# Last expert of a mixture layer: scatter by tokens onto transposed x rows kept in four PSUM banks, with the gate row applied to y

**Profile.** How to read it: one execution, slowest core, us unless ns; L and a number is a source line. 1 busy time by engine, 2 the same in 40 slices (tenths; PEclk the granted TensorE clock), 3 DMA queues, 4 the chain that set the end, 5 groups by cost and what they waited for, 6 DMA issues and landing times.

```text
span 1808.9 us, 26420 instructions
## 1 busy us (share of the span) xinstructions
PE 1726.8 (95%) x9882; PEld 1466.5 (81%) x9882; DVE 1082.7 (60%) x1448; ACT 834.7 (46%) x1097; POOL 23.0 (1%) x46
## 2 busy tenths in 40 slices
PE   6899899999989999999989989997999999999997
PEld 4788678888878887788778779996888888888885
DVE  2646446345534333333455657664798998898896
ACT  3512553222224332122343354343777777777773
POOL 0000000000000000000000000000000000000000
PEclk7899999999999999999989999996999999999998
DMA  8564202333224326632537404543898998998884
GB/s 308 181 227 166 91 2 93 94 93 93 94 70 140 93 75 192 197 93 67 188 130 250 158 6 144 183 147 104 281 364 324 349 345 321 348 340 321 340 329 161
DMA packets 209173, 339.18 MB, mean 188 GB/s; under 512 B 13728, under 2 KB 152504, under 8 KB 202944
## 3 DMA queue, kind: packets, MB, share of 16 engines
q1 hardware_dynamic: 201392, 295.24, 47.8%
q0 software_dynamic: 5920, 42.47, 6.4%
q10 hardware_dynamic: 1776, 0.27, 0.1%
HBM read 336.89 MB, written 1.05 MB: 187 GB/s over the span
## 4 chain that ended last, share of the span: by engine, by line
PE 91%; DVE 5%; ACT 3%; issue 1%; DMA 0%; SPq 0%; DVEq 0%; ACTq 0%
PE psA L595 67%; PE psB L595 20%; PE psB L725 1%; DVE wlo L1492 1%; ACT whi L1192 1%; PE psA L1066 1%; ACT L1192 0%; DVE tmp L1492 0%; PE psB L1043 0%; DMA xrows<-ctx 0%; DVE elo L1492 0%; DVE hf L1589 0%; PE psA L645 0%; PE psB L678 0%; DVE moe L1492 0%
## 5 line engine op out<-in xcount | busy, mean ns | idle before, releaser
L1192 ACT ACTIVATE whi<-raw 128x1024 fp32r<-128x1024 f32 x212 | 213.0, 1052 | 623.0 <-PE psA L595 566.1
L1492 DVE TENSOR_TENSOR wlo<-raw,whi 128x1024 fp32r<-128x1024 f32 x212 | 250.1, 1222 | 382.9 <-ACT whi L1192 382.2
L1492 DVE TENSOR_TENSOR elo<-eraw,ehi 128x896 fp32r<-128x896 f32 (+2 forms) x384 | 396.0, 1088 | 54.2 <-ACT ehi L1192 53.6
L1192 ACT ACTIVATE ehi<-eraw 128x896 fp32r<-128x896 f32 (+2 forms) x384 | 342.6, 945 | 120.1 <-PE psA L595 68.9
L595 PE MATMUL psA<-hhi,whi 128*128 128x512 f32 (+1 forms) x864 | 311.1, 360 | 4.9 <-DVE hlo L1603 2.9
L595 PE MATMUL psA<-hlo,whi 128*128 128x512 f32 (+1 forms) x864 | 310.0, 359 | 0.0
L595 PE MATMUL psA<-hhi,wlo 128*128 128x512 f32 (+1 forms) x864 | 309.9, 359 | 0.0
L595 PE MATMUL psA<-ehi,ghi 128*128 128x512 f32 (+1 forms) x512 | 188.5, 368 | 2.4 <-issue 2.4
L595 PE MATMUL psA<-elo,ghi 128*128 128x512 f32 (+1 forms) x512 | 189.1, 369 | 0.0
L595 PE MATMUL psA<-ehi,glo 128*128 128x512 f32 (+1 forms) x512 | 188.7, 369 | 0.0
L595 PEld LDWEIGHTS psA<-hhi,whi 128*128 128x128 f32 x864 | 163.9, 190 | 29.9 <-issue 3.2
(11 more groups left out here) (252 smaller groups left out, 2441.5 us busy)
## 6 DMA issues: line engine op xcount, KB each, us to landing
eraw<-moe_w SPq DMA_DIRECT2D x256, 448.0 KB, 5.1
raw<-w_in SPq DMA_DIRECT2D x104, 512.0 KB, 4.7
eraw<-moe_w SPq DMA_DIRECT2D x96, 512.0 KB, 5.9
raw<-ffn_w SPq DMA_DIRECT2D x60, 512.0 KB, 4.4
modmix<-w_mod POOLq DMA_DIRECT2D x24, 1024.0 KB, 5.7
modffn<-w_mod POOLq DMA_DIRECT2D x16, 1024.0 KB, 6.4
modfirst<-w_mod SPq DMA_DIRECT2D x8, 1024.0 KB, 16.7
raw<-w_branch SPq DMA_DIRECT2D x16, 512.0 KB, 4.3
```

Of the source, the lines that this page charges most:

```text
L1192: return nc.scalar.activation(out, in_, func, **k)
L1492: return V.tensor_tensor(out, a, b, op)
```

**Timings so far.**

| what | value |
|---|---|
| time, median of 3 runs | 1805.23 us (1805.21, 1805.23, 1810.78) |
| profiled execution, its own time | 1810.73 us |
| its span | 1808.9 us |
| TensorE busy (matmul) | 1726.8 us, 95% |
| VectorE busy | 1082.7 us, 60% |
| ScalarE busy | 834.7 us, 46% |
| granted TensorE clock, mean of the span | 0.966 |
| granted clock 1560 to 1770 us | 1.00 |
| granted clock 1770 to 1797 us | 0.97 |
| granted clock 1797 to 1809 us | 0.50 |

**Reference program.**

```python
def swiglu(h, w1, w3, w2):
    return (jax.nn.silu(h @ w1) * (h @ w3)) @ w2

def moe_swiglu(h, router_w, router_b, w1, w3, w2):
    logits = (h @ router_w + router_b).astype(jnp.float32)
    top_v, top_i = lax.top_k(logits, TOP_K)
    p = jax.nn.softmax(top_v, axis=-1)
    combine = jnp.sum(jax.nn.one_hot(top_i, N_EXPERTS, dtype=jnp.float32) * p[..., None], axis=-2)
    out = combine[..., 0:1].astype(h.dtype) * swiglu(h, w1[0], w3[0], w2[0])
    for e in range(1, N_EXPERTS):
        out = out + combine[..., e:e + 1].astype(h.dtype) * swiglu(h, w1[e], w3[e], w2[e])
    return out
...
        x = x + g1_l * m_l
        h_l = rms_norm(x, g_norm2[layer]) * (1.0 + sc2_l) + sh2_l
        x = x + g2_l * channel_mixer(h_l, layer, ffn_w1, ffn_w3, ffn_w2, router_w, router_b, moe_w1, moe_w3, moe_w2)
```

**Modification.** In expert 7 alone: the additions of expert 6 to `moe` being done, VectorE applies the gate to `xT` at the third down unit. After down unit `j` = 3 TensorE spreads the gate column over all partitions (8 float32 matmuls with the identity into `psB[:, 0:2]`), which ScalarE copies to `g2row`. After `j` = 5 it turns `xT` back into rows (16 float32 matmuls with the identity) into the four banks of `psA`, which stay open for accumulation. When y is complete, VectorE multiplies it by the token weight and by `g2row` in two halves; ScalarE and VectorE split each half; the scatter is 8 matmuls of 512 columns, with `sca` as the weights and y as the moving side, that add onto the four banks. ScalarE copies the banks of the first 128 tokens, VectorE those of the other 128, and four stores take the place of two. The diff, with the context cut:

```diff
@@ -227,6 +227,8 @@
         grow = at("grow", [P, D], F32, region2 + 4 * 7168)
+        g2row = at("g2row", [P, D], F32, region2 + 4 * 7168)
+        weighted = at("weighted", [P, D], F32, region2)
         combB = at("combB", [P, NEXP, SEQ], F32, region2 + 4 * 2048)
@@ -311,6 +313,9 @@
         out_turned = sem("out_turned")
+        out_first = sem("out_first")
+        weighted_ready = sem("weighted_ready")
+        g2_placed = sem("g2_placed")
         squares = sem("squares")
@@ -359,7 +364,6 @@
         up_taken = [sem(f"up_taken{k}") for k in range(3)]
-        down_ready = [sem(f"down_ready{k}") for k in range(3)]
         down_taken = [sem(f"down_taken{k}") for k in range(3)]
@@ -378,7 +382,7 @@
         tok_lo = sem("tok_lo")
-        pos_spread = sem("pos_spread")
+        rows_spread = sem("rows_spread")
         pos_placed = sem("pos_placed")
@@ -561,10 +565,11 @@
             for half in range(2):
-                sp.wait_ge(out_placed, (half + 1) * KC // 2)
-                cols = slice(half * D // 2, (half + 1) * D // 2)
-                sp.dma_start(t["out"].rearrange("b (n p) d -> p (b n) d", p=P)[:, :, cols], xrows[:, 0:LBLK, cols]).then_inc(out_stored, 16)
-            sp.wait_ge(out_stored, 32)
+                cols = slice(half * 512, (half + 1) * 512)
+                for b, placed in enumerate((out_first, out_placed)):
+                    sp.wait_ge(placed, half + 1)
+                    sp.dma_start(t["out"][0][b * P:(b + 1) * P, cols], xrows[:, b, cols]).then_inc(out_stored, 16)
+            sp.wait_ge(out_stored, 64)
@@ -1093,7 +1098,7 @@
                                 pe.wait_ge(pos_placed if half else combine_copied, 1)
-                                spread_routing(range(4 * half, 4 * half + 4), psB[:, 2:4, :], pos_spread)
+                                spread_routing(range(4 * half, 4 * half + 4), psB[:, 2:4, :], rows_spread)
                             if first and u == 1:
@@ -1127,6 +1132,18 @@
                                 turn_gathered(e + 1)
+                            if j == 3 and final:
+                                pe.wait_ge(scattered_added, 2 * e)
+                                for c in range(KC):
+                                    last = mm(psB[:, c // 4, (c % 4) * P:(c % 4 + 1) * P],
+                                              mod[:, l, G2, c, 0:1].broadcast_to([P, P]), ident[:])
+                                last.then_inc(rows_spread, 1)
+                            if j == 5 and final:
+                                for c in range(KC):
+                                    pe.wait_ge(x_final, c + 1)
+                                    for b in range(LBLK):
+                                        mm(psA[:, 2 * b + c // 4, (c % 4) * P:(c % 4 + 1) * P], xT[:, c, b * P:(b + 1) * P], ident[:],
+                                           c % 4 == 0, False)
@@ -1137,8 +1154,14 @@
                         gathered_expert(NEXP - 1)
+                        pe.wait_ge(sca_ready, NEXP)
                         for half in range(2):
-                            scatter(half, NEXP - 1)
+                            pe.wait_ge(y_lo_ready, NEXP + half)
+                            for b in range(LBLK):
+                                for k, y in enumerate((yhi, ylo)):
+                                    last = mm(psA[:, 2 * b + half, :], sca[:, b * P:(b + 1) * P], y[:, half * 512:(half + 1) * 512],
+                                              False, k == 1)
+                                last.then_inc(out_turned, 1)
                     with pe.Else():
@@ -1149,15 +1172,13 @@
                             feed_forward(2, EXP_CHUNKS, T, e * EXP_UNITS + first_exp, e * EXP_CHUNKS, e * KC)
-
-            for c in range(KC):
-                pe.wait_ge(x_final, c + 1)
-                if c >= 4:
-                    pe.wait_ge(out_placed, c - 3)
-                for b in range(LBLK):
-                    last = nc.tensor.transpose(psA[:, c % 4, b * P:(b + 1) * P], xT[:, c, b * P:(b + 1) * P], ident[:])
-                last.then_inc(out_turned, 1)
-
+                        pe.wait_ge(x_final, KC)
+                        for half in range(2):
+                            for b in range(LBLK):
+                                for c in range(4 * half, 4 * half + 4):
+                                    last = mm(psA[:, 2 * b + half, (c % 4) * P:(c % 4 + 1) * P], xT[:, c, b * P:(b + 1) * P], ident[:],
+                                              c % 4 == 0, c % 4 == 3)
+                                last.then_inc(out_turned, 1)
@@ -1450,7 +1471,7 @@
                                 half = u // 4 - 1
-                                act.wait_ge(pos_spread, half + 1)
+                                act.wait_ge(rows_spread, half + 1)
                                 f(posB[:, 4 * half:4 * half + 4].rearrange("p e n -> p (e n)"),
@@ -1458,7 +1479,16 @@
                                 place_gathered(j - 1, e + 1, psB[:, 0:2, :])
-
+                            if j == 4 and final:
+                                act.wait_ge(rows_spread, 3)
+                                f(g2row[:], psB[:, 0:2, :].rearrange("p a n -> p (a n)"), ACT.Copy).then_inc(g2_placed, 1)
+
+                        if final:
+                            for half in range(2):
+                                cols = slice(half * 512, (half + 1) * 512)
+                                act.wait_ge(weighted_ready, 1 + half)
+                                f(yhi[:, cols], weighted[:, cols], ACT.Copy).then_inc(y_hi_ready, 1)
+                            return
                         act.wait_ge(cw_placed, e + 1)
@@ -1481,6 +1511,11 @@
                         down_his(EXP_CHUNKS, e * EXP_UNITS + first_exp, KC // 2 - 1)
+
+            for half in range(2):
+                cols = slice(half * 512, (half + 1) * 512)
+                act.wait_ge(out_turned, 2 * half + 1)
+                f(xrows[:, 0, cols], psA[:, half, :], ACT.Copy).then_inc(out_first, 1)
@@ -2037,6 +2072,11 @@
                     V.tensor_copy(c, psA[:, 1, 511:512] if not isinstance(n, int) or n else psB[:, 3, 511:512]).then_inc(cw_placed, 1)
+
+                def final_x():
+                    for c in range(KC):
+                        V.scalar_tensor_tensor(out=xT[:, c, 0:T], in0=moe[:, c, :], scalar=mod[:, l, G2, c, 0:1], in1=xT[:, c, 0:T],
+                                               op0=ALU.mult, op1=ALU.add).then_inc(x_final, 1)
@@ -2071,11 +2111,27 @@
                             gathered_lo(e + 1)
+                        if u == UPU + 2 and final:
+                            dve.wait_ge(scattered_added, 2 * e)
+                            final_x()
 
                     if first:
                         dve.wait_ge(pos_placed, 2)
                     at_ = posB[:, e, :] if isinstance(e, int) else posB[:, ds(e, 1), :].rearrange("p o n -> p (o n)")
                     V.tensor_scalar(sca[:], at_, slot_of[:, 2:3], None, ALU.is_equal).then_inc(sca_ready, 1)
+                    if final:
+                        dve.wait_ge(ew_used, NEXP * GU)
+                        dve.wait_ge(g2_placed, 1)
+                        dve.wait_ge(x_final, KC)
+                        for half in range(2):
+                            cols = slice(half * 512, (half + 1) * 512)
+                            V.scalar_tensor_tensor(out=weighted[:, cols], in0=psB[:, 2 + half, :], scalar=cw[:, e:e + 1],
+                                                   in1=g2row[:, cols], op0=ALU.mult, op1=ALU.mult).then_inc(weighted_ready, 1)
+                        for half in range(2):
+                            cols = slice(half * 512, (half + 1) * 512)
+                            dve.wait_ge(y_hi_ready, e + 1 + half)
+                            tt(ylo[:, cols], weighted[:, cols], yhi[:, cols].bitcast(F32), ALU.subtract).then_inc(y_lo_ready, 1)
+                        return
                     dve.wait_ge(y_hi_ready, e + 1)
@@ -2102,9 +2158,6 @@
                     gathered_expert(NEXP - 1)
-                    for half in range(2):
-                        add_scattered(half, NEXP - 1)
-                    dve.wait_ge(scattered_added, 2 * NEXP)
@@ -2159,13 +2212,12 @@
                     dve.wait_ge(down_taken[2], NEXP * KC + 2)
-                for c in range(KC):
-                    V.scalar_tensor_tensor(out=xT[:, c, 0:T], in0=moe[:, c, :], scalar=mod[:, l, G2, c, 0:1], in1=xT[:, c, 0:T],
-                                           op0=ALU.mult, op1=ALU.add).then_inc(x_final, 1)
-            dve.wait_ge(x_final, KC)
-            for c in range(KC):
-                dve.wait_ge(out_turned, c + 1)
-                V.tensor_copy(xrows[:, 0:LBLK, c * P:(c + 1) * P], psA[:, c % 4, 0:LBLK * P].rearrange("p (b n) -> p b n", n=P)).then_inc(out_placed, 1)
+                    final_x()
+                    dve.wait_ge(x_final, KC)
+            for half in range(2):
+                cols = slice(half * 512, (half + 1) * 512)
```

(2 more changed lines are left out.)

**Effect.** The edit hardly moved the run time (-0.2%).

| | before | after |
|---|---|---|
| time, median of 20 runs each | 1806.58 us (1804.79 to 1810.78) | 1803.14 us (1800.85 to 1807.69) |
| ratio | | 0.998, 95% interval 0.9974 to 0.9987 |
| profiled execution, its own time | 1810.73 us | 1803.01 us |
| its span | 1808.9 us | 1801.2 us |

The change makes the kernel faster by 3.4 us, 0.2% (2.3 to 4.7 us by the interval). Forecast were 7.7 us less and 1797.6 us; the measured median lies just outside the range of 1794 to 1803 us. The 20 runs also put the kernel before 1.35 us above the median of its first three.

What follows compares the result with a forecast made beforehand. The prediction took TensorE's own work to bound the kernel until the last down product, then a serial chain. Saving 10.5 us there, less 2.8 us for moved work, gave 7.7 us less: 1797.6 us, between 1794 and 1803 us.

Steps and rivals of the forecast that it cites:

- TensorE is the limit up to the last down product, and behind it stands a serial chain: End of expert 7: TensorE bound by its own work to 1790.16 us, then 18.7 us of engine-to-engine handovers.
- What leaves the chain behind that product saves 10.5 us: After the last down product: additions to moe, gate on xT, sixteen transposes and 256-column copies go, saving 10.5 us.
- The first link: After the last down product: two products with the gate row and the first half's split, done after 2.2 us.
- The scatter and the copy end 5.0 us after the last product: After the last down product: eight scatter matmuls end at 4.3 us, a copy at 5.0 us.
- The last store ends 3.2 us after the last copy, since 1 MB has to leave in any case: End of the kernel: stores run from 5.0 to 8.2 us after the last down product, as 1 MB must leave.
- The moved work costs 2.8 us: Between TensorE's last down units: 24 float32 matmuls take 3.2 us, some 0.4 us hidden in a wait, 2.8 us more.
- VectorE's gate on xT does not starve the last units: Last down units: with 3.3 us more on VectorE, its last lo part still ends near 1789 us, before the last unit.
- The way in which the time could have ended slower: Last two units starved of lo parts, they and the scatter at 1.2 GHz: near 1808.5 us; slower by over 0.3%: 0.04.
- The range: Whole kernel: 1794 to 1803 us around 1797.6 us, since earlier single runs lay 5.5 us apart.

**Why the prediction was wrong.**

It forecast a gain of 7.7 us and 1797.6 us (1797.5 by its own sum); the kernel went from 1806.58 to 1803.14 us, a gain of 3.4 us (0.2%). The direction was right, the size more than twice too large. The main cause is two misses of 2.1 us each. The work moved in between TensorE's down products was priced at 2.8 us and cost 4.9 us, because a float32 matmul was taken to cost what a float32 transpose costs; and the stores at the end took 5.3 us in place of 3.2, because a 16 KB packet of an instruction queue fell among their last data. The chain from the last down product to the last copy took another 1.0 us more than forecast.

- **TensorE is the limit up to the last down product, and behind it stands a serial chain.** Right. Before, 18.7 us lay between that product and the end; after, 11.3 us (1789.93 to 1801.2).
- **What leaves the chain behind that product saves 10.5 us.** The mechanism was right, the size was off: it saved 7.5 us. The first link, from the end of the last product to the first scatter matmul, was forecast at 2.2 us and measured 2.4 us.
- **The scatter and the copy end 5.0 us after the last product.** They end after 5.96 us, 0.2 us of it from the first link. The matmuls of the scatter were priced at the 2.4 GHz level, but having idled 2.4 us TensorE dropped to the 1.2 GHz level in the middle of them. With ten filler matmuls in that wait the granted clock stayed at 1.00 and the scatter took 2.11 us in place of 2.83, and the last copy ended 0.8 us sooner. This term was mis-sized by 0.7 to 0.8 us.
- **The last store ends 3.2 us after the last copy, since 1 MB has to leave in any case.** This step failed: it took 5.3 us, and 5.1 us in a second profile of the same kernel. A 16 KB packet of an instruction queue ran for 0.97 us at 1798.82 us, the stores' last packet followed at 1799.77 us, and the last store landed 4.6 us after its issue. It isn't the four stores: with two larger ones it was 5.5 us. With ten matmuls of 4 columns added to TensorE's program, almost free of work, no instruction packet fell among the last data and the end came 3.0 us after the last copy. Only TensorE's program had grown, which points to it as the program that the packet belongs to; by what rule its length sets the packet's place, no run shows. Nor are 3.2 us from the last copy a fixed price for 1 MB: without such a packet in the way it was 3.0 to 4.2 us, more where the last copy followed sooner on the first store's issue, while from that issue to the end it was 4.7 to 5.3 us in four profiles, and 6.5 to 7.5 us in the four where the packet fell among the last data. The Trainium skill, Runtime: NRT & Kernel Launch, section Instruction fetch mechanics, says that each engine fetches its program in blocks of 16 KiB through a DMA queue of its own as it runs, and that this is mostly hidden. The packet here has that size; at the end of the program, where the last store is all that is waited for, it was not hidden and cost 2.1 us.
- **The moved work costs 2.8 us.** This step failed too: it cost 4.91 us. The price came from seven float32 transposes in a row of 0.93 us, 0.13 us each. They kept the next product away for only 0.68 us (1772.40 to 1773.08), so a transpose cost 0.10 us, and 24 of them would have come to 2.3 us where the prediction put 3.2; that error hid part of the other one. The eight matmuls of the gate column appear as 16 rows of the trace and take 1.71 us, the sixteen that turn x appear as 32 rows and take 3.48 us. With the same tiles sent as PE transposes there were 8 and 16 rows, 0.79 and 1.67 us, and the stretch to the last down product fell from 16.07 to 13.34 us. So a 128x128 float32 matmul costs 0.21 to 0.22 us and a transpose 0.10 us at a granted clock of 1.00. The Trainium skill, FP8 and Floating Point Precision, section TensorE Precision Notes, counts four passes for a true float32 matmul. The runs here show two rows for each, at twice the cost of a transpose; what one row holds inside, no run here shows. The trace before could have warned: the state products of the retention, 24 matmuls in the code, stand in it as 48 rows:

```profile
1773.08 0.48 PE L595 MATMUL psB<-ehi,eupT_hi 128*128 128x512 f32 x1
L595 PE MATMUL psB<-mix,kdec x48: 273/275/275, 201.2 to 1043.8; 128*128 128x128 f32 x48
```

- **VectorE's gate on xT does not starve the last units.** Right. The last lo part ended at 1783.7 us, before the seventh of the eight units began at 1784.2. The way in which the time could have ended slower did not come about.
- **The range.** Its middle rested on 1805.2 us as the time before, the lower of two levels seen in three runs; 20 runs put it at 1806.6 us. The span of the profile fell by just the forecast 7.7 us, but that was luck: 5.1 us of it lay ahead of the change, and 4.3 us of these within the first 55 us, where the same program met another granted clock (0.82 in place of 0.56 from 20 to 50 us). A change of under 0.3%, as it came out, had been given a chance of 0.18.

The sum closes: of the 10.5 us, 1.0 us went in the chain up to the last copy and 2.1 us at the stores, and 4.9 us were paid for the moved work. That leaves 2.6 us in the profiles, and the runs say 3.4 us (2.3 to 4.7). With transposes for those matmuls, ten filler matmuls of 512 columns and two stores together the time was 1799.31 us, a ratio of 0.9962 (0.9948 to 0.9976), a gain of 6.9 us, though that kernel leaves x out of its output and is a measurement only.

**What to carry to other kernels.**

Before float32 matmuls with an identity are moved under a busy TensorE, count how the trace shows them: rows against matmuls in the code, and start to start to the next product. A cheap transpose is no price for a matmul that has to accumulate. The gate column does not have to; eight transposes spread it in 0.79 us in place of 1.71 us, though no run has that edit alone. When work is moved from an idle tail into a bound phase, its full cost there comes off the gain, so here 4.9 of 7.5 us went back. And when two profiles differ by what one hoped for, compare the stretch ahead of the change first.

**What the hardware showed that was not expected.**

- A 16 KB packet of an instruction queue that falls among the stores' last data delays the end: 5.3, 5.1, 5.5 and 3.9 us from the last copy to the end with it, in the changed kernel twice, with two stores and with transposes; 3.2, 3.0, 3.8 and 4.2 us without, before the change, with ten tiny matmuls, with ten large ones and with all three edits. Counted from the first store's issue the two groups part: 6.5 to 7.5 us with it, 4.7 to 5.3 us without.
- In all five profiles with four stores the second store's issue is long, 0.68 to 1.41 us where the others take 0.33 to 0.45 us, and ends 0.36 to 0.39 us after an earlier 16 KB packet of the same instruction queue. That this packet holds the issue up fits all five, but no run moves it alone; with two stores an issue during that packet took 0.42 us.
- Ten matmuls of 4 columns in TensorE's wait did not keep the clock: the scatter behind them took 2.83 us, as without them, at a granted clock of 0.84 from 1789.9 to 1795.2 us; ten of 512 columns did, with 1.00 and 2.11 us.
- The same program started its first layer at 50.99 us in one profile and at 55.18 us in another, with granted clocks of 0.82 and 0.56 from 20 to 50 us and spans of 1801.2 and 1805.9 us. These 4.2 us are most of the 4.7 us between the two spans, and more than what the change brings.
